# Which rows of an expert gather read both tables at once: two of eight slots instead of three

## The chip, the cores and the metric

The kernel runs on one core of a Trainium2 chip. The metric is the device time of one execution in microseconds. Before the change it took 1530.04 us, the median of three runs (1529.01 to 1530.32).

## The reference, cut to what matters

Two transformer blocks run over 256 tokens with 1024 features, in float32. The part that the change touches is the last one, an expert layer (PEER): per token 8 heads choose 16 of 16384 experts each, and each chosen expert has one row of 1024 numbers in table U and one in table V.

```python
best, pos = lax.top_k(cand, K)            # K = 16, for each of 8 heads
idx = jnp.take_along_axis(cand_idx, pos, axis=-1)
g = jax.nn.softmax(best, axis=-1)
u = expert_u[idx]
v = expert_v[idx]
act = jax.nn.gelu(jnp.einsum('td,thkd->thk', xt, u))
return jnp.einsum('thk,thkd->td', (g * act).astype(xt.dtype), v)
```

So each token needs 128 rows of U, a dot product with each, a weight from the GELU of that dot, and the weighted sum of 128 rows of V. Where the GELU comes out as exactly zero, the row of V is not needed.

## The kernel before

The 256 tokens are two blocks of 128, one token per partition. The kernel walks through `ROWS` = 256 *rows*: row `i` is, for the 128 tokens of block `i // 128`, one chosen expert each. A row is fetched by indirect DMAs that GpSimd issues, from indices in `idx`: 128 descriptors, one table row per partition. `SLOTS` = 8 buffers `UV[0..7]` of 2048 columns hold the rows; row `i` uses slot `i % 8`. The slots lie in the tiles `attn` (slots 0, 1, 2, 5) and `late` (slots 3, 4, 6, 7). I call eight rows in a line a round.

There are two ways to fetch a row, and `JOINT` says which slot uses which:

- A **joint** slot takes U and V in one DMA of 8 KB per token from the table `expert_uv` (L650), a side by side copy of both that the kernel makes earlier on the same queue.
- A slot that reads **apart** takes U first (L657, 4 KB per token). After the weight of the row is known, VectorE makes a second index list `idx_v` (`pick_row`, L2489 and L2494) in which every token with weight zero gets an index beyond the table; such a token's row is skipped. Then GpSimd fetches V with it (L667). This happens `V_LAG` = 6 rows after the U of the same row, so `row_v(i - 6)` stands behind `row(i)` in GpSimd's program.

For each row the work then goes: VectorE takes the dot of U with the token (`row_dot`, L2480), ScalarE takes the GELU (L1694) and the weight (L1698), and spreads the weight on a diagonal 128x128 matrix (L1687) in the tile `wrg`, and TensorE adds diagonal times V to the sum in PSUM in two matmuls of 512 columns, each of which the trace counts as two (L1246 in the unrolled parts, L1283 in the loops). A joint row is spread and weighed at its own step `i`; a row read apart is spread at step `i + 7` and weighed at step `i + 8` (`weighed_at`, `spread_at`).

What each DMA waits for on GpSimd, in program order, is this. The DMA of a joint row waits until TensorE has weighed the row that was in the slot before (`row_used`). The DMA of U waits only for the dot of that earlier row (`dot_ready`). The DMA of V waits for the new index list (`rows_picked`) and for `row_used` of the slot's earlier row. GpSimd's queue is in order, so one wait holds all that stands behind it. The last eight rows (from `LAST_FROM` = 248) are all read jointly; those whose slot otherwise reads apart go to other tiles that are idle by then (`LAST`), and their diagonals to `wig`.

Beside this, in the rounds up to about row 80, TensorE still makes the queries and scores of later heads, and VectorE takes the top 16 of each head in parts spread between the dots (L2383 to L2451).

Of the kernel before, what the change touches and what calls it, by code (L numbers as in the profile page):

```python
# [26 lines left out]
D = 1024  # L27
# [20 lines left out]
UNDER_WAY = 3  # L48
SLOTS = 8

JOINT = (1, 4, 7)
LAST_FROM = ROWS - SLOTS
V_LAG = 6
NO_ROW = float(1 << 20)
# [129 lines left out]
def two_blocks(nc, wstream, x_t, mem_t, cols, const, head_gains, c_rows, positions, w_krope, w_uq, w_ukv,  # L184
               w_rg, w_ig, sub_keys, w_ada, expert_u, expert_v, out):
    with ExitStack() as ctx:
        def sb(name, shape, dt=F32):
            return ctx.enter_context(nc.sbuf_tensor(name, shape, dt))
# [6 lines left out]
        def sem(name):  # L195
            return ctx.enter_context(nc.semaphore(name))
# [5 lines left out]
        XN = sb("XN", [P, KC, T])  # L202
# [27 lines left out]
        mid = sb("mid", [P, 8 * 259 + 4 * 768])  # L230
# [4 lines left out]
        ada = sb("ada", [P, 2 * D])  # L235
# [15 lines left out]
        latw = sb("latw", [P, 2 * MH * QKH + MH * 128])  # L251
# [55 lines left out]
              for t, s in ((attn, 0), (attn, 2), (attn, 3), (late, 0), (late, 1), (attn, 1), (late, 2), (late, 3))]  # L307
        apart = [k for k in range(SLOTS) if k not in JOINT]
        LAST = dict(zip(apart, [MEM[:, :, :].rearrange("p c t -> p (c t)"), X[:, :, :].rearrange("p c t -> p (c t)"),
                                XN[:, :, :].rearrange("p c t -> p (c t)"), ada[:, :], latw[:, 0:2 * D]]))  # L310
        tk = SQ[:, :, :].rearrange("p c t -> p (c t)")
        TK2, CAND, CAND2 = (tk[:, a * T:(a + 1) * T] for a in range(1, 4))
        small = tk[:, 1024:1536]
# [85 lines left out]
        row_landed = [sem(f"row_landed{k}") for k in range(SLOTS)]  # L399
        v_landed = [row_landed[k] if k in JOINT else sem(f"v_landed{k}") for k in range(SLOTS)]  # L400
        tokens_marked, rows_picked = sem("tokens_marked"), sem("rows_picked")
# [79 lines left out]
        def separate(rows):  # L481

            return rows // SLOTS * (SLOTS - len(JOINT)) + sum(k not in JOINT for k in range(rows % SLOTS))

        def joint(i):
            return i % SLOTS in JOINT or i >= LAST_FROM

        def place(i):
            return LAST[i % SLOTS] if i >= LAST_FROM and i % SLOTS not in JOINT else UV[i % SLOTS]

# [87 lines left out]
        def _(gp):  # L578
# [55 lines left out]
            def row(i):  # L634
# [11 lines left out]
                at = bass.IndirectOffsetOnAxis(ap=idx[:, n % 3, k:k + 1], axis=0)  # L646
                if s in JOINT:
                    if i >= SLOTS:
# [2021 lines left out]
```

## Time and profile before

| | |
|---|---|
| median of 3 runs | 1530.04 us |
| the profiled execution | 1530.01 us |
| its span, first to last instruction | 1528.3 us |
| TensorE busy | 1401.7 us (92%) |
| VectorE busy | 1169.1 us (76%) |
| ScalarE busy | 777.6 us (51%) |
| GpSimd busy | 498.6 us (33%) |
| DMA of the software queue | 396.41 MB, 70.4% of 16 engines |
| mean granted TensorE clock | 0.979 |

The profile lists for each engine its busy time, for each group of instructions their number and mean, and what ended the idle time before them. A releaser called "issue" means that the profile shows nothing that the engine waited for; "remote" is a releaser that it could not name. The DMA share is the mean busy share of the core's 16 DMA engines. The first expert row is issued at 881.0 us and the last instruction ends at 1528.3 us.

### The profile page before, as it was taken

How to read it: one execution, taken by the hardware profiler on the slowest of the kernel's cores; microseconds unless marked ns; L12 is line 12 of the kernel's file. 1: busy time of each engine (PE TensorE's matmuls, PEld its weight loads, DVE VectorE, ACT ScalarE, POOL GpSimd, SP SyncE). 2: the span in 40 equal slices, each digit the busy share in tenths (PEclk: the TensorE clock that was granted, in tenths of full speed). 3: DMA queues.
4: the chain of work that ended last, by engine and by line, in shares of the span. 5: the costliest groups of instructions: out<-in, count | busy, mean ns of one | idle time of the engine just before them, and what ended most of it. 6: DMA issues, size and time to landing. Idle time of an engine off the chain costs nothing.

```text
span 1528.3 us, 24332 instructions
## 1 busy us (share of the span) xinstructions
PE 1401.7 (92%) x7668; PEld 1042.6 (68%) x7668; DVE 1169.1 (76%) x2780; ACT 777.6 (51%) x1804; POOL 498.6 (33%) x600
## 2 busy tenths in 40 slices
PE   9999999999999999999999988989888778887887
PEld 8888899898888999998989964444433333333333
DVE  6667988887769888788897688776687767777664
ACT  6656544456566444476963435444444443444433
POOL 1111011111111111111110055666666666666662
PEclk9999999999999999999999999999999999999999
DMA  9999899999998999999999579999999999999997
GB/s 350 346 340 338 275 409 399 389 402 338 354 329 329 383 397 411 382 364 321 352 350 340 174 273 335 376 376 344 366 370 378 379 352 383 381 366 386 366 394 307
DMA packets 141595, 542.67 MB, mean 355 GB/s; under 512 B 22655, under 2 KB 22799, under 8 KB 128064
## 3 DMA queue, kind: packets, MB, share of 16 engines
q0 software_dynamic: 101904, 396.41, 70.4%
q1 hardware_dynamic: 39168, 142.97, 25.1%
q10 hardware_dynamic: 432, 2.19, 0.4%
q8 instruction: 44, 0.72, 0.2%
q14 instruction: 47, 0.39, 0.1%
HBM read 576.08 MB, written 135.27 MB: 465 GB/s over the span
## 4 chain that ended last, share of the span: by engine, by line
PE 34%; DVE 15%; DMA 13%; issue 8%; ACT 5%; POOL 3%; another core or an unknown queue 2%; POOLq 0%; DVEq 0%; ACTq 0%
PE PS L1246 4%; DMA attn<-expert_uv,idx 4%; PE PS L742 4%; DMA late<-expert_uv,idx 4%; DVE attn L2480 3%; PE PS L731 3%; PE PS L722 3%; DMA ada<-w_ada 3%; PE PS L727 3%; DVE late L2480 3%; PE PS L748 2%; PE PS L1283 2%; PE PS L1204 1%; PE PS L771 1%
## 5 line engine op out<-in xcount | busy, mean ns | idle before, releaser
L1349 ACT ACTIVATE early_splits<-ring 128x1024 fp32r<-128x1024 f32 x166 | 175.3, 1056 | 90.8 <-PE PS L742 71.9
L1775 DVE TENSOR_TENSOR early_splits<-ring,early_splits 128x1024 fp32r<-128x1024 f32 x166 | 202.5, 1221 | 23.5 <-ACT early_splits L1349 23.1
L2480 DVE CUSTOM_DVE_ANT_0 late<-late,PS 128x1024 f32<-128x1024 f32 x126 | 153.1, 1215 | 56.5 <-DMA late<-expert_uv,idx 40.4
L1283 PE MATMUL PS<-late,wrg 128*128 128x512 f32 x288 | 147.6, 642 | 51.5 <-issue 31.1
L1694 ACT ACTIVATE gel<-dot 128x1 f32<-128x1 f32 x256 | 51.3, 201 | 271.5 <-DVE dot L2480 168.2
L2480 DVE CUSTOM_DVE_ANT_0 attn<-attn,PS 128x1024 f32<-128x1024 f32 x125 | 151.8, 1214 | 43.1 <-DMA attn<-expert_uv,idx 26.2
L1283 PE MATMUL PS<-attn,wrg 128*128 128x512 f32 x288 | 140.7, 626 | 14.9 <-issue 9.3
L1283 PEld LDWEIGHTS PS<-late,wrg 128*128 128x128 f32 x288 | 54.4, 198 | 135.1 <-issue 101.5
L667 POOL DMA_INDIRECT attn<-expert_v,idx_v x93 | 93.3, 1003 | 117.5 <-DVE idx_v L2494 41.5
L1246 PE MATMUL PS<-late,wrg 128*128 128x512 f32 x208 | 101.9, 618 | 24.3 <-ACT wrg L1687 17.2
L1283 PEld LDWEIGHTS PS<-attn,wrg 128*128 128x128 f32 x288 | 57.4, 204 | 95.3 <-issue 84.1
L657 POOL DMA_INDIRECT attn<-expert_u,idx x93 | 87.7, 943 | 103.0 <-DVE idx L2451 75.0
L1246 PE MATMUL PS<-attn,wrg 128*128 128x512 f32 x208 | 97.1, 600 | 5.6 <-issue 5.3
L593 POOL DMA_DIRECT2D expert_uv<-expert_v x49 | 27.1, 552 | 229.8 <-DMA expert_uv<-expert_u 218.3
L987 PE MATMUL PS<-product_split,early_splits 128*128 128x256 f32 x344 | 96.7, 281 | 1.7 <-DVE early_splits L1775 1.7
L991 PE MATMUL PS<-product_split,early_splits 128*128 128x256 f32 x344 | 97.3, 283 | 0.0
L992 PE MATMUL PS<-product_split,early_splits 128*128 128x256 f32 x344 | 97.1, 282 | 0.0
L1687 ACT ACTIVATE wrg<-con,wts 128x128 f32<-128x128 f32 x248 | 88.8, 392 | 8.4
L593 POOL DMA_DIRECT2D expert_uv<-expert_u x49 | 27.0, 552 | 199.1 <-DMA expert_uv<-expert_v 198.2
L1349 ACT ACTIVATE late_split<-ring 128x1024 fp32r<-128x1024 f32 x65 | 68.6, 1055 | 44.0 <-PE PS L742 33.2
L1246 PEld LDWEIGHTS PS<-late,wrg 128*128 128x128 f32 x208 | 38.9, 194 | 74.9 <-issue 74.5
L1775 DVE TENSOR_TENSOR late_split<-ring,late_split 128x1024 fp32r<-128x1024 f32 x65 | 79.2, 1219 | 6.9 <-ACT late_split L1349 6.8
(451 smaller groups left out, 3348.7 us busy)
## 6 DMA issues: line engine op xcount, KB each, us to landing
ring<-wstream SPq DMA_DIRECT2D x258, 512.0 KB, 9.0
expert_uv<-expert_u POOLq DMA_DIRECT2D x64, 1024.0 KB, 14.2
expert_uv<-expert_v POOLq DMA_DIRECT2D x64, 1024.0 KB, 16.3
ada<-w_ada POOLq DMA_DIRECT2D x32, 512.0 KB, 10.4
late<-w_ada POOLq DMA_DIRECT2D x16, 512.0 KB, 14.1
late<-wstream SPq DMA_DIRECT2D x4, 512.0 KB, 10.3
attn<-expert_u,idx POOLq DMA_INDIRECT x93
attn<-expert_v,idx_v POOLq DMA_INDIRECT x93
```

The costliest lines, as they stand in the source:

```text
L657: gp.indirect_dma_start(UV[s][:, 0:D], None, expert_u, at).then_inc(row_landed[s], 16)
L667: gp.indirect_dma_start(UV[s][:, D:2 * D], None, expert_v, bass.IndirectOffsetOnAxis(ap=idx_v[:, s:s + 1], axis=0), bounds_check=NKEYS * N ...
L742: mm = pe.matmul(PS[:, bank, :].rearrange("p (s t) -> p s t", s=2), hi_of(u)[:, k * P:(k + 1) * P], x[:, :, k, :], start=(k == 0), stop=(k ...
L987: mm = pe.matmul(out_o, whi, FH[:, par, :], start=first and o % 2 == 0, stop=False, skip_group_check=True)
L991: pe.matmul(out_o, wlo, FH[:, par, :], start=False, stop=False, skip_group_check=True)
L992: mm = pe.matmul(out_o, whi, FL[:, par, :], start=False, stop=last, skip_group_check=True)
L1246: mm = pe.matmul(PS[:, 2 * b + g, :], diagonal(r), place(r)[:, D + g * 512:D + (g + 1) * 512], start=r == first_weighed[b], stop=r == last ...
L1283: mm = pe.matmul(PS[:, 2 * (first // (8 * EXPK)) + g, :], DIAG[:, m, :], UV[m][:, D + g * 512:D + (g + 1) * 512], start=False, stop=False, ...
L1349: act.activation(hi_of(u), raw(u), ACT.Copy).then_inc(hi_ready, 1)
L1687: act.activation(diagonal(i), ident, ACT.Copy, scale=wts[:, i % 8:i % 8 + 1]).then_inc(diag_ready, 1)
L1775: ve.tensor_tensor(lo_of(u), raw(u), hi_of(u).bitcast(F32), ALU.subtract).then_inc(units_begun, 1)
L2480: ve.tensor_tensor_reduce(row, row, H2N[n // 8], 1.0, 0.0, ALU.mult, ALU.add, dot[:, n % 2, k:k + 1]).then_inc(dot_ready, 1)
```

## The change

The joint slots become 1 and 5, where they were 1, 4 and 7. So slots 4 and 7 now read U and V apart, and slot 5, which read apart, now reads jointly. One more slot of eight reads apart. The last eight rows need one more place of their own, and it is the tile `mid`.

```diff
-JOINT = (1, 4, 7)
+JOINT = (1, 5)
...
         apart = [k for k in range(SLOTS) if k not in JOINT]
         LAST = dict(zip(apart, [MEM[:, :, :].rearrange("p c t -> p (c t)"), X[:, :, :].rearrange("p c t -> p (c t)"),
-                                XN[:, :, :].rearrange("p c t -> p (c t)"), ada[:, :], latw[:, 0:2 * D]]))
+                                XN[:, :, :].rearrange("p c t -> p (c t)"), ada[:, :], latw[:, 0:2 * D], mid[:, 0:2 * D]]))
```

The order of GpSimd's DMAs in one round before, from behind a joint row of slot 1 to the V of slot 2 (the next entry is the joint row of slot 1 again). L650 is a joint read, L657 a read of U, L667 a read of V:

```order
L667 DMA late<-expert_v,idx_v 128x1024
L657 DMA attn<-expert_u,idx 128x1024
L657 DMA late<-expert_u,idx 128x1024
L667 DMA attn<-expert_v,idx_v 128x1024
L650 DMA late<-expert_uv,idx 128x2048
L667 DMA late<-expert_v,idx_v 128x1024
L657 DMA attn<-expert_u,idx 128x1024
L657 DMA late<-expert_u,idx 128x1024
L667 DMA attn<-expert_v,idx_v 128x1024
L650 DMA late<-expert_uv,idx 128x2048
L657 DMA attn<-expert_u,idx 128x1024
L667 DMA attn<-expert_v,idx_v 128x1024
```

With the joint row that follows, that is 3 joint reads, 5 of U and 5 of V: 13 DMAs. The same engine now, from behind a joint row of slot 5 to the V of slot 6 (the next entry is the joint row of slot 5 again):

```order
L667 DMA late<-expert_v,idx_v 128x1024
L657 DMA late<-expert_u,idx 128x1024
L667 DMA attn<-expert_v,idx_v 128x1024
L657 DMA late<-expert_u,idx 128x1024
L657 DMA attn<-expert_u,idx 128x1024
L667 DMA attn<-expert_v,idx_v 128x1024
L650 DMA attn<-expert_uv,idx 128x2048
L667 DMA late<-expert_v,idx_v 128x1024
L657 DMA attn<-expert_u,idx 128x1024
L667 DMA late<-expert_v,idx_v 128x1024
L657 DMA late<-expert_u,idx 128x1024 x2
L667 DMA late<-expert_v,idx_v 128x1024
```

With the joint row that follows, that is 2 joint reads, 6 of U and 6 of V: 14 DMAs. The joint reads now stand four rows apart, where they stood three, three and two apart.

TensorE at the end of its program before, from the fourth of the rows 248 to 255 on (each entry is the weighing of one row; `wig` marks the last eight rows, `wrg` those before them):

```order
L1246 MATMUL PS<-late,wig 128x512 x2
L1246 MATMUL PS<-attn,wrg 128x512 x2
L1246 MATMUL PS<-ada,wig 128x512 x2
L1246 MATMUL PS<-late,wrg 128x512 x2
L1246 MATMUL PS<-latw,wig 128x512 x2
L1246 MATMUL PS<-late,wig 128x512 x2
```

These are rows 252, 245, 253, 246, 254, 255. Now:

```order
L1246 MATMUL PS<-late,wrg 128x512 x2
L1246 MATMUL PS<-ada,wig 128x512 x2
L1246 MATMUL PS<-attn,wig 128x512 x2
L1246 MATMUL PS<-late,wrg 128x512 x2
L1246 MATMUL PS<-latw,wig 128x512 x2
L1246 MATMUL PS<-late,wrg 128x512 x2
L1246 MATMUL PS<-mid,wig 128x512 x2
```

These are rows 244, 252, 253, 246, 254, 247, 255. Row 244 and row 247 are now weighed eight steps later than before, and row 245 is weighed at its own step, ahead of this piece.

## Rows read from the trace of the kernel before

**Rows 1.** Busy time by stretch (us, busy us of each engine with instructions, TensorE clock, DMA).
```profile
core 0: us, PE busy (x) PEld busy (x) DVE busy (x) ACT busy (x) POOL busy (x), PEclk, DMA share, GB/s
880.00:1060.00 180.00, 159.02 (x481) 88.97 (x480) 139.15 (x464) 79.58 (x247) 106.95 (x112) 0.96 0.92 340
1060.00:1100.00 40.00, 36.81 (x106) 19.07 (x105) 28.90 (x95) 17.54 (x57) 25.39 (x27) 1.00 0.97 365
1100.00:1500.00 400.00, 322.14 (x694) 132.24 (x693) 289.08 (x885) 167.12 (x541) 259.93 (x269) 0.95 0.98 377
```
**Rows 2.** DMA view, 1100 to 1500 us: packets by size.
```profile
DMA packets 38873, 150.85 MB, mean 377 GB/s; under 512 B 10183, under 2 KB 10183, under 8 KB 30746
```
**Rows 3.** GpSimd's instruction groups, 1100 to 1500 us.
```profile
L667 POOL DMA_INDIRECT attn<-expert_v,idx_v x63 | 63.2, 1003 | 70.5 <-DVE idx_v L2494 22.4 <-issue 19.2 <-remote 13.8
L657 POOL DMA_INDIRECT attn<-expert_u,idx x60 | 56.5, 942 | 18.3 <-issue 16.5 <-DVE dot L2480 0.9 <-PE PS L1283 0.6
L667 POOL DMA_INDIRECT late<-expert_v,idx_v x41 | 41.4, 1011 | 17.8 <-issue 11.6 <-PE PS L1283 6.3
L650 POOL DMA_INDIRECT late<-expert_uv,idx x41 | 38.4, 937 | 14.2 <-issue 11.0 <-PE PS L1283 2.9 <-PE PS L1246 0.3
L657 POOL DMA_INDIRECT late<-expert_u,idx x40 | 37.5, 937 | 12.2 <-issue 11.9 <-DVE idx_v L2494 0.3
L650 POOL DMA_INDIRECT attn<-expert_uv,idx x21 | 20.4, 969 | 6.4 <-issue 5.8 <-PE PS L1283 0.3 <-DVE idx_v L2494 0.3
```
**Rows 4.** GpSimd's waits, 1100 to 1500 us (total us, times, longest).
```profile
POOL attn L667 <- DVE idx_v L2494: 22.4, 9, 3.5
POOL attn L667 <- remote: 13.8, 5, 3.5
POOL attn L667 <- PE PS L1283: 10.9, 6, 3.5
POOL late L667 <- PE PS L1283: 6.3, 3, 3.2
POOL attn L667 <- PE PS L1246: 4.1, 1, 4.1
POOL late L650 <- PE PS L1283: 2.9, 4, 1.9
```
**Rows 5.** Timeline of one row's picking and of GpSimd's spacing, 1303 to 1306 us.
```profile
1303.53 0.15 DVE L2489 TENSOR_SCALAR no_row<-wts 128x1 f32<-128x1 f32 x1
1303.78 0.16 DVE L2494 TENSOR_TENSOR idx_v<-no_row,idx 128x1 uint32<-128x1 f32 x1
1303.86 0.42 DVE L2407 MAX8 best<-SQ 128x8 f32<-128x256 f32 x1
...
1303.94 0.99 POOL L667 DMA_INDIRECT late<-expert_v,idx_v  x1 [0.30 <-PE PS L1283]
...
1305.24 0.94 POOL L657 DMA_INDIRECT attn<-expert_u,idx  x1 [0.30 <-issue]
```
**Rows 6.** DMA view of 1470 to 1500 us: packets.
```profile
DMA packets 2786, 11.67 MB, mean 389 GB/s; under 512 B 702, under 2 KB 702, under 8 KB 2022
q0 software_dynamic: 2784, 11.65, 99.2%
```
**Rows 7.** The same view of 1170 to 1200 us.
```profile
DMA packets 2982, 11.25 MB, mean 375 GB/s; under 512 B 764, under 2 KB 764, under 8 KB 2454
q0 software_dynamic: 2981, 11.24, 98.4%
```
**Rows 8.** The chain that ended last, pieces around one round and at the end.
```profile
1302.70 7.21 DMA attn<-expert_uv,idx
...
1336.37 7.25 DMA late<-expert_uv,idx
...
1513.40 9.69 PE PS L1246 x22
```

## The prediction

> **What bounds the kernel now.** I read the busy time by stretch first. The expert rows run from 881 us to the end, and from 1100 to 1500 us the 16 DMA engines are busy for 98% of the time at 377 GB/s, while VectorE is busy for 289 of 400 us and TensorE for 322 [rows 1]. So in this stretch the gather is held by the bytes in the first place. From 880 to 1060 us it is less so: the DMA share is 0.92, and TensorE, which still makes queries there, is busy for 159 of 180 us [rows 1].
>
> The second view is GpSimd's groups, since GpSimd issues every one of these DMAs. From 1100 to 1500 us it issues 269 [rows 1]. The six groups of rows 3, with three more DMAs of the last rows, are busy for about 259 us, 0.94 us for a read of U or a joint read and 1.00 us for a read of V. A further 0.30 us lies before each even when nothing is waited for [rows 5], 269 x 0.30 = 80.7 us. That leaves 400 - 259.9 - 80.7 = 59.4 us in which it really waits. The stretch holds 60 + 40 reads of U, 41 + 21 joint reads [rows 3] and the three of the last rows: 165 rows, 20.6 rounds of eight, 19.4 us a round. So **a round now is 19.4 us**: 16.5 us in which GpSimd can't issue faster, and 2.9 us of waiting. GpSimd is only 15% away from being the bound itself, and this is where the change puts its extra work.
>
> The third view is what these 2.9 us wait for [rows 4], always with 0.30 us per time taken off. For TensorE (a slot not yet weighed): 24.2 - 14 x 0.30 = 20.0 us, 0.97 a round. For the index list: 22.4 - 2.7 = 19.7 us, 0.96 a round. For a releaser that the profile can't name: 13.8 - 1.5 = 12.3 us, 0.60 a round. The rest, some 7.4 us or 0.36 a round, has no name. The waits stand almost all ahead of a read of V. In the chain the pieces around them are a joint read that takes 7.2 us to land [rows 8]; the dots come in row order, so a late joint row holds the index lists behind it. Such a wait is back-pressure: GpSimd had run ahead, and the DMA queue was full meanwhile.
>
> **The change, part by part.** Rows 0 to 247 are 31 rounds; the last one is all joint before and after, so what follows counts 31 times.
>
> *Bytes.* Slots 4 and 7 now read apart, and slot 5 jointly, so one row more per round skips the V of tokens with weight zero. How many tokens that is comes from the packets [rows 2]. Of 4 KB there are 30746 - 10183 = 20563; 100 reads of U take 12800 of them and the early half of the output 128, so 7635 belong to the 104 reads of V, 73 tokens of 128. A row that changes to reading apart thus saves 55 x 4096 bytes = 0.225 MB, which at 377 GB/s [rows 1] is **0.60 us a round**. That is the upper bound of the gain. Two 4 KB packets could cost more than one of 8 KB. To bound that I compare two stretches at a full queue. From 1470 to 1500 us 764 packets of 8 KB make 54% of the bytes and the rate at a full queue is 11.67 MB / (30 us x 0.992) = 392 GB/s [rows 6]. From 1170 to 1200 us it is 528 packets, 38%, and 11.25 / (30 x 0.984) = 381 GB/s [rows 7]. So 16 points of share go with 2.9%. The change takes the share from 44% (8127 of the packets in rows 2) to about 30%, so by this slope 2.5% of the rate, 0.47 us, is given back and 0.13 us a round remains. Other pairs of stretches differ as much without any difference in share, so I take nearly the whole saving, 0.55 us, and keep 0.13 for the range. The DMA engines alone would then allow a round of about 18.85 us.
>
> *GpSimd.* A round has 14 DMAs for 13: one joint read goes (0.94 + 0.30 us), a read of U (0.94 + 0.30) and one of V (1.00 + 0.30) come [rows 3, 5], **1.3 us more a round**, 17.8 us for 16.5. If it still had to wait for the whole 2.9 us, a round would be 20.7 us. It need not, because much of that waiting exists only as GpSimd is early. The two stretches meet here: 17.8 us of issue beside 18.85 us of transfer leave 1.05 us a round for waits that are not back-pressure.
>
> *Waits that change place.* The U reads of slots 4 and 7 now wait for the dot of the old row only, no longer for TensorE; that frees them by several us. Their V reads take over the wait for TensorE, six rows later, and wait for the index list as well. Behind each such read stand the U read of the next row and everything after it. Slot 5 goes the other way. I give these moves nothing net.
>
> *VectorE.* One more pair of L2489 and L2494 a round takes 0.33 us from 1303.53 to 1303.86 [rows 5]. VectorE is idle for 28% of the stretch [rows 1], so the cost is nothing; if that cover is gone it is 31 x 0.33 = 10 us. *ScalarE and TensorE* do as much as before; rows 4 and 7 of a round are spread and weighed eight steps later.
>
> *The end.* TensorE works without a break from row 252 on, 22 matmuls in 9.69 us [rows 8], 0.44 us each. From the weighing of row 252 to the end the order has six rows before and six after, so nothing; row 244 now stands just ahead of it, 1.8 us at most if it is not hidden by the wait for the dot. I take nothing.
>
> *The sum.* The waits for TensorE come mostly from TensorE being 80% busy and from its lower clock (0.95 in the mean, so stretches at 1.2 GHz), and not from the DMAs being behind. I expect these 0.97 us and the unnamed 0.36 us to stay, while the waits for the index list and the unknown releaser go, as GpSimd is no longer early. A round is then 17.8 + 0.97 + 0.36 = 19.13 us, **0.27 us less**. From 1060 to 1500 us there are 22 such rounds, 5.9 us. In the nine before them TensorE binds as well, and I count half, 1.2 us. Together 7.1 us of the profiled 1530.01 us, which is also the median within 0.03 us: 1522.9, and with a little of the tail's 1.8 us against it **1523.5 us**. The DMA share in 1100 to 1500 us should then be near 0.97.
>
> **A rule that speaks against it.** The trace shows 269 DMAs in 400 us [rows 1], 1.49 us apart, with the engines at 98%: several are in flight, and no fixed time per transfer is paid on the path. The Trainium skill, *DMA: Bandwidth & Descriptors*, section "Anatomy of one DMA — SWDGE (gpsimd) path", fits the time of one such DMA as about 2.0 us plus its bytes at 436 GB/s. By that, an estimate from the page, a joint read is 4.4 us and the pair that replaces it 3.2 + 2.7 = 5.9 us, 1.5 us a round and 45 us in all. The row shows the spacing of two DMAs to be shorter than that fixed part, so it overlaps here, and I follow the row; the rule's way is the last rival below.
>
> **The rivals.**
> *Bytes alone decide.* All of the 2.9 us is back-pressure and shrinks as far as it must. For it: the DMA share stays at 98% through every one of these waits. Against it: waits for TensorE of up to 4.1 us [rows 4], and a GpSimd that can refill the queue only by 1 us a round. It gives 22 x 0.60 + 9 x 0.30 = 15.9 us, 1514.
> *Nothing measurable.* Either the smaller packets give the saving back (22 x 0.13 = 3 us, 1527), or the waits that stay come to just what is freed: 17.8 + 1.6 = 19.4 us. It gives 1527 to 1533. Results within 0.2%, 3.1 us, are what a measurement of this kernel can't tell from no change.
> *GpSimd's issue becomes the bound, slower.* At the reads of V GpSimd stands in order behind the index list or TensorE, and catches up too slowly afterwards. It decides as soon as more than 1.6 of the 2.9 us stay. With the unnamed releaser's 0.60 us staying too, a round is 19.73 us, 22 x 0.33 = 7.3 us more; with the index list's 0.96 us as well, 20.7 us, 22 x 1.3 = 29 us. The first nine rounds have slack on GpSimd (107 us busy and 112 x 0.30 = 34 us of 180 [rows 1]) and add nothing. It gives 1537, in the extreme 1559. For it: thirteen of the fourteen gaps between DMAs would be at the minimum, and the six reads of V a round are six chances to stand.
> *Transfers cost by their number.* One more at 1.49 us a round is 31 x 1.49 = 46 us, 1576. The same sort of time comes from the skill's fit.
> *The change does nothing it says* can be set aside: the order of GpSimd's DMAs shows 14 a round.
>
> **How the numbers follow.** The forecast, 1516 to 1527: 0.35. Bytes alone, below 1516: 0.20. Nothing measurable, 1527 to 1533: 0.18. GpSimd's issue, above 1533: 0.25. By number: 0.02. So faster 0.55, same 0.18, slower 0.27. The range reaches from 1510, the bytes' 1514 with some of the present idle DMA time won too, to 1541, past the first figure of the slower rival; outside are its extreme and the rule, near 0.15. For the cases on the faster side alone it would be 1510 to 1527.
>
> **What would show it.** In the profile after: 186 reads of V and 186 of U where there were 155 and 155; some 7 MB less on the software queue; GpSimd with 31 x 1.3 = 40 us more of issue and 45 to 50 us less of waiting; the waits for the index list nearly gone, those for TensorE as before; a DMA share of 0.96 to 0.98. A share at 0.98 with GpSimd's waits at 1 us a round means that bytes decided. The forecast is wrong if the share falls under 0.95 with the waits for the index list still there, or if the last TensorE block starts later against the last DMA.

## The result, and the profile after

The changed kernel takes 1568.82 us in the median of nine runs (1565.01 to 1577.7), beside 1530.7 us for the kernel before on the same chips. The ratio is 1.0252, 95% interval 1.0231 to 1.0274: 38 us slower. One of the ten executions of the kernel before took 3482.66 us; neither the median nor the ratio rests on it. The prediction had 1523.5 us, in a range up to 1541.

The busy time by stretch of the changed kernel, with the columns of [rows 1] (us, busy us of each engine with its instructions, TensorE clock, DMA share, GB/s):

```profile
880.00:1060.00 180.00, 155.37 (x476) 87.01 (x475) 138.90 (x470) 78.18 (x241) 111.81 (x115) 0.97 0.90 320
1060.00:1100.00 40.00, 35.59 (x101) 19.46 (x101) 27.98 (x95) 16.59 (x55) 26.33 (x27) 0.96 0.93 328
1100.00:1500.00 400.00, 314.26 (x642) 129.80 (x641) 277.37 (x892) 154.88 (x503) 259.41 (x268) 0.90 0.92 339
```

Beside [rows 1], the DMA share from 1100 to 1500 us fell from 0.98 to 0.92 and the rate from 377 to 339 GB/s, while GpSimd issued 268 DMAs in the 400 us where it had issued 269. That is the thing to see: GpSimd puts out the same number of DMAs in the same time, and a round now has 14 of them instead of 13. 268 / 14 = 19.1 rounds in 400 us, 20.9 us a round; before it was 19.4 us. In the first rounds, up to 1100 us, where TensorE still makes queries, it went from 20.5 to 21.5 us (139 DMAs at 13 a round and 142 at 14, from the first expert row on). So some ten rounds cost 1.0 us each and the other 21 cost 1.5 us, some 40 us in all. From the first expert DMA to the last the changed kernel needs 662.4 us where it needed 624.2 (881.6 to 1544.0 us, before 881.0 to 1505.2), 38.2 us more.

The same stretch by GpSimd's groups (line engine op, count, busy us, mean ns, idle us before them and what ended it), the counterpart of [rows 3]:

```profile
L667 POOL DMA_INDIRECT late<-expert_v,idx_v x76 | 76.1, 1001 | 50.8 <-issue 25.9 <-PE PS L1283 14.6 <-DVE idx_v L2494 8.5
L657 POOL DMA_INDIRECT late<-expert_u,idx x78 | 73.8, 947 | 23.8 <-issue 19.5 <-DVE dot L2480 2.4 <-PE PS L1283 1.2
L667 POOL DMA_INDIRECT attn<-expert_v,idx_v x38 | 38.3, 1007 | 39.3 <-remote 11.9 <-DVE idx_v L2494 10.5 <-issue 7.9
L650 POOL DMA_INDIRECT attn<-expert_uv,idx x38 | 36.4, 957 | 11.6 <-issue 11.0 <-remote 0.3 <-DVE idx_v L2494 0.3
L657 POOL DMA_INDIRECT attn<-expert_u,idx x38 | 35.7, 940 | 11.6 <-issue 10.1 <-DVE dot L2480 0.9 <-PE PS L1283 0.6
```

The durations are those of before. Reckoned as in the prediction, without 0.30 us per DMA, GpSimd waited for 400 - 259.4 - 80.4 = 60.2 us, where it had waited for 59.4 us. Per round that is 3.1 us beside 2.9 us. The prediction had 1.33 us here. Nor did the named waits go as forecast. The counterpart of [rows 4] (total us, times, longest):

```profile
POOL late L667 <- PE PS L1283: 14.6, 7, 3.4
POOL attn L667 <- remote: 11.9, 4, 3.3
POOL attn L667 <- DVE idx_v L2494: 10.5, 4, 3.8
POOL late L667 <- DVE idx_v L2494: 8.5, 4, 4.0
POOL attn L667 <- PE PS L1283: 7.2, 3, 3.6
```

The index list and the releaser without a name still hold the V reads for 30.9 us, beside 36.2 us before. With 0.30 us per time taken off, that is 27.3 us or 1.4 us a round, where the prediction had nothing and before had 1.56 us.

The bytes were saved as forecast. The software queue of the whole run, from the page of the changed kernel:

```profile
q0 software_dynamic: 106368, 388.99, 69.2%
```

388.99 MB, against 396.41 MB before: 7.4 MB less. They bought nothing. Of the signs that the prediction named, 186 reads of U and 186 of V are there, and so is its sign of being wrong: a DMA share under 0.95 with the waits for the index list still there.

### The profile page after: what moved, and what is told of

It reads as the page before. It is cut to its first block, busy times and chain, and to the rows that moved or that the text cites. A ratio compares the mean times of both kernels' runs of the same rounds, so it can differ in the third digit from the quotient of the medians.

```text
span 1568.3 us, 24516 instructions
## 1 busy us (share of the span) xinstructions
PE 1418.2 (90%) x7668; PEld 1050.4 (67%) x7668; DVE 1176.0 (75%) x2842; ACT 775.8 (49%) x1804; POOL 531.3 (34%) x631
## 3 DMA queue, kind: packets, MB, share of 16 engines
q0 software_dynamic: 106368, 388.99, 69.2%
q1 hardware_dynamic: 39168, 142.97, 24.3%
## 4 chain that ended last, share of the span: by engine, by line
PE 41%; DVE 15%; DMA 9%; issue 8%; ACT 4%; another core or an unknown queue 3%; POOL 2%; DVEq 0%; POOLq 0%; ACTq 0%
PE PS L1246 7%; PE PS L1283 6%; DMA attn<-expert_uv,idx 5%; PE PS L742 4%; PE PS L731 3%; PE PS L722 3%; PE PS L727 3%; DMA ada<-w_ada 3%; DVE attn L2480 3%; DVE late L2480 3%; PE PS L748 2%; PE PS L771 1%; PE PS L873 1%; PE PS L987 1%
## 5 line engine op out<-in xcount | busy, mean ns | idle before, releaser
L1283 PE MATMUL PS<-attn,wrg 128*128 128x512 f32 x288 | 160.6, 700 | 79.5 <-issue 53.7
L1775 DVE TENSOR_TENSOR early_splits<-ring,early_splits 128x1024 fp32r<-128x1024 f32 x166 | 202.6, 1221 | 24.3 <-ACT early_splits L1349 23.9
L1283 PEld LDWEIGHTS PS<-attn,wrg 128*128 128x128 f32 x288 | 59.5, 217 | 170.5 <-issue 134.7
L667 POOL DMA_INDIRECT late<-expert_v,idx_v x124 | 124.4, 1003 | 98.4 <-issue 34.4
L1283 PE MATMUL PS<-late,wrg 128*128 128x512 f32 x288 | 136.2, 615 | 2.0 <-ACT wrg L1687 1.5
L657 POOL DMA_INDIRECT late<-expert_u,idx x124 | 117.4, 947 | 39.9 <-issue 32.3
L1246 PE MATMUL PS<-attn,wrg 128*128 128x512 f32 x208 | 103.4, 633 | 28.6 <-issue 14.3
L1283 PEld LDWEIGHTS PS<-late,wrg 128*128 128x128 f32 x288 | 57.9, 202 | 81.0 <-issue 77.3
L1246 PE MATMUL PS<-late,wrg 128*128 128x512 f32 x208 | 99.8, 618 | 5.3 <-issue 5.3
L1246 PEld LDWEIGHTS PS<-attn,wrg 128*128 128x128 f32 x208 | 39.8, 200 | 81.7 <-issue 81.6
L657 POOL DMA_INDIRECT attn<-expert_u,idx x62 | 58.8, 949 | 93.3 <-DVE idx L2451 74.7
```

Source lines behind the costliest of these rows:

```text
L657: gp.indirect_dma_start(UV[s][:, 0:D], None, expert_u, at).then_inc(row_landed[s], 16)
L667: gp.indirect_dma_start(UV[s][:, D:2 * D], None, expert_v, bass.IndirectOffsetOnAxis(ap=idx_v[:, s:s + 1], axis=0), bounds_check=NKEYS * N ...
L1246: mm = pe.matmul(PS[:, 2 * b + g, :], diagonal(r), place(r)[:, D + g * 512:D + (g + 1) * 512], start=r == first_weighed[b], stop=r == last ...
L1283: mm = pe.matmul(PS[:, 2 * (first // (8 * EXPK)) + g, :], DIAG[:, m, :], UV[m][:, D + g * 512:D + (g + 1) * 512], start=False, stop=False, ...
L1775: ve.tensor_tensor(lo_of(u), raw(u), hi_of(u).bitcast(F32), ALU.subtract).then_inc(units_begun, 1)
```

## The experiments

All ratios below are to the kernel before on the same chip, with their 95% intervals. The kernel before itself drifted between 1528.9 and 1538.6 us from chip to chip, so only ratios are compared. The changed kernel's own is 1.0252.

**Is it TensorE?** In the changed kernel TensorE's granted clock fell from 0.95 to 0.90, and no named releaser held GpSimd's V reads for longer than TensorE (the lines above). So the first rival to GpSimd's issue was TensorE falling behind. Both kernels with half of its work, and with it half of the output, left out in the loops:

```diff
-                        for g in range(2):
+                        for g in range(1):
                             mm = pe.matmul(PS[:, 2 * (first // (8 * EXPK)) + g, :], DIAG[:, m, :],
```

> The kernel before, but the loops over the expert rows (L1283) weigh only the first 512 of the 1024 columns: half of TensorE's work there is left out, and with it half of the output. Theory I (GpSimd's issue: 14 DMAs a round at 1.27 us plus some 3 us of waits that are not back-pressure set the round): TensorE has no part, 1525 to 1531. Theory T (TensorE: it falls behind, at its lower clock, and frees slots late): before, it costs a little only, so 1515 to 1530.

> The changed kernel with the same half of TensorE's work left out in the loops. Theory I: as the changed kernel, 1563 to 1572. Theory T: most of the 38 us go, 1545 or less, since a row takes 0.9 us instead of 1.7 and the slots come free at once after the dot.

Measured: 0.9976 (0.9954 to 0.9998) for before, 1.0189 (1.0143 to 1.0236) for the changed kernel. Half of TensorE's matmuls are worth 0.6% by the medians and 1.3% at the far ends of the two intervals, not the 2.5% of the change. TensorE's clock fell meanwhile, to 0.76 from 1100 to 1450 us, so its busy time fell only from 273 to 207 us; but GpSimd's waits for TensorE ahead of its V reads fell from 21.3 to 6.3 us there. Theory T, that TensorE is the main cause, falls. GpSimd's waits did not vanish, they moved: those for the index list grew from 18.7 to 33.9 us, and all together are 3.0 us a round beside 3.2. VectorE's waits in the changed kernel with half of the work, 1100 to 1450 us (total us, times, longest):

```profile
DVE idx_v L2494 <- remote: 43.5, 14, 5.6
```

With TensorE out of the way VectorE stands 14 times, 3.1 us each, ahead of the index list; in the changed kernel as it is, it does so 8 times, 19.5 us in all.

**Is it TensorE's clock?**

```diff
                     for m in range(SLOTS):
+                        if first == 9 * EXPK and m in JOINT:
+                            for _ in range(2):
+                                pe.matmul(PS[:, 4, 0:T], ident, ones, start=True, stop=True)
```

> The changed kernel with two small matmuls (128x256, result unused) ahead of each joint row on TensorE in the last loop, rows 144 to 247, thirteen rounds, so that TensorE does not stand still as long before it. Theory T with the clock as cause: the granted clock in 1250 to 1500 us rises from 0.90 to 0.95 or more and the time falls by 8 us or more, to 1560 or less. Theory T without the clock, or theory I: no gain, 1566 to 1575.

Measured: 1.0203 (1.0156 to 1.0251), and the clock from 1100 to 1500 us was 0.93 where it was 0.90. The ratio is 0.5% lower, but its interval reaches over that of the changed kernel, so the times alone can't tell a gain of 8 us from none. The trace of one execution speaks against a gain: GpSimd issued 269 DMAs from 1100 to 1500 us, where it had issued 268, so the rounds are as long as they were. The clock did not reach the 0.95 that the test was meant to give, which makes it a weak test by itself. The stronger one is the run before it: with half of TensorE's work and a clock of 0.76, lower than any other here, the changed kernel was no slower (1.0189).

**Is it the place of the joint rows?**

```diff
-JOINT = (1, 5)
+JOINT = (1, 4)
```

> JOINT = (1, 4): the number of DMAs and bytes of the changed kernel, slots 1 and 4 joint, 7 and 5 apart, so the joint rows stand three and five apart instead of four and four. Theory I: the number decides, 1563 to 1573. Theory P (the place of the joint rows decides, not their number): nearer to 1530 than to 1568. Theory T: five rows behind one joint row, so the same or worse, 1565 to 1580.

Measured: 1.0311 (1.0257 to 1.0366), 1578 us at before's 1530. That is above the range of theory I and inside that of theory T. The place may have some weight, 0.6%, though the intervals of the two places overlap. The number of DMAs is the same and both places are slower than before by 2.5% or more; the run without one V read, below, has joint slots 1 and 5 and 13 DMAs a round, and is as fast as before.

**The issue alone.** The kernel before got one more DMA a round whose indices all lie beyond the table:

```diff
...
+            gp.memset(no_rows[:], 1 << 20).then_inc(no_rows_set, 1)
+            gp.wait_ge(no_rows_set, 1)
             for i in range(ROWS):
                 row(i)
                 if i >= V_LAG:
                     row_v(i - V_LAG)
+                if i % SLOTS == 3 and i < LAST_FROM:
+                    if i >= SLOTS:
+                        gp.wait_ge(nothing_landed, 16 * (i // SLOTS))
+                    gp.indirect_dma_start(nothing[:, 0:16], None, expert_v.rearrange("n (a b) -> (n a) b", b=16),
+                                          bass.IndirectOffsetOnAxis(ap=no_rows[:, 0:1], axis=0),
+                                          bounds_check=NKEYS * NKEYS - 1, oob_is_err=False).then_inc(nothing_landed, 16)
```

> The kernel before with one more indirect DMA on GpSimd in each of 31 rounds, all of whose indices lie beyond the table, so that it moves no row. Nothing waits for it but the next one of its kind. Theory I (GpSimd can't issue more per round; its waits of about 3 us a round do not shrink when it is busier): 31 x 1.3 = 40 us more, 1563 to 1575. Theory D (the DMA engines or the place of the slots decide): 1530 to 1540.

Measured: 1.0242 (1.0208 to 1.0276). A DMA that moves nothing costs as much as the whole change. The reverse, the changed kernel without the V read of slot 7, so that this slot is weighed with old data:

```diff
                 s = i % SLOTS
-                if joint(i):
+                if joint(i) or s == 7:
                     return
...
-                    ve.wait_ge(v_landed[s], 16 * (i // SLOTS))
+                    if s != 7:
+                        ve.wait_ge(v_landed[s], 16 * (i // SLOTS))
...
-                pe.wait_ge((row_landed if joint(r) else v_landed)[r % SLOTS], 16 * (r // SLOTS + 1))
+                pe.wait_ge((row_landed if joint(r) or r % SLOTS == 7 else v_landed)[r % SLOTS], 16 * (r // SLOTS + 1))
...
-                        pe.wait_ge(v_landed[m], turn * 16 + 16 * (r // SLOTS + 1))
+                        pe.wait_ge((row_landed if m == 7 else v_landed)[m], turn * 16 + 16 * (r // SLOTS + 1))
```

> The changed kernel without the read of V for slot 7 (work left out: an eighth of the rows are weighed with old data). 13 DMAs a round as before, and about 0.3 MB less per round. Theory I: 31 x 1.3 = 40 us less than the changed kernel, 1524 to 1534. Theory D (position of slots, landing of joint rows): still 1550 or more.

Measured: 0.9978 (0.9958 to 0.9998). Taking one DMA a round away brings the time back to that of before. Its DMA engines then run at 345 GB/s from 1100 to 1500 us, far below before's 377, with the same time: the rate of bytes did not hold the kernel before either. The two runs together carry the argument, since one adds and one removes the suspect. The same empty DMA in the changed kernel, 15 a round:

> The changed kernel with the same empty DMA once a round, 15 in all. By T = n x 1.27 + 3 us: another 40 us, ratio to before 1.050 to 1.056. If the pauses are in truth a wait that can be filled: the added DMA would now eat them, ratio 1.03 or less.

Measured: 1.0509 (1.0479 to 1.0539). Nothing of it was absorbed.

**Bytes alone.** `NO_ROW = 0` reads every token's V, in either kernel:

```diff
-NO_ROW = float(1 << 20)
+NO_ROW = 0.0
```

> NO_ROW = 0 in the kernel before: every token's V is read, none skipped. Five rows of eight read 55 rows of 4 KB more, 1.13 MB a round, 3.0 us at 377 GB/s: 93 us more, ratio 1.06.

> NO_ROW = 0 in the changed kernel: the bytes of a round are then the same as in all_before, and only the 14th DMA differs. If each of the two bounds acts by itself (a round is the longer of 8.39 MB / 377 GB/s = 22.2 us and 14 x 1.49 = 20.9 us): the same time as all_before within 5 us. If the 14th DMA costs its 1.3 us on top of the bytes: 40 us more than all_before.

Measured: 1.021 (1.019 to 1.023) and 1.0272 (1.0243 to 1.0302). The first expectation was three times too large, because it took 377 GB/s for the full rate. Its counterpart for the changed kernel is the stronger fact: six rows of 55 x 4 KB, 1.35 MB a round more, changed nothing that can be told from noise (1.0272 beside 1.0252, with overlapping intervals). Of the two forecasts for it neither came exactly: on one chip it took 7.5 us more than the kernel before with every V read, and not 40 us, so with a full queue the 14th DMA costs little. Busy time and DMA view of the changed kernel with every V read, 1100 to 1450 us:

```profile
1100.00:1450.00 350.00, 272.08 (x567) 112.89 (x566) 250.59 (x804) 136.60 (x443) 228.66 (x237) 0.91 1.02 407
```

```profile
DMA packets 34280, 142.42 MB, mean 407 GB/s; under 512 B 3806, under 2 KB 3806, under 8 KB 29992
```

407 GB/s, where the changed kernel has 337 in the same time. This is what a full queue carries here.

**Where do the bytes take over?**

```diff
-JOINT = (1, 5)
+JOINT = (1, 3, 5, 7)
```

> JOINT = (1, 3, 5, 7): four joint slots, 12 DMAs a round, 0.23 MB a round more than the kernel before. If GpSimd's issue were the only bound: 31 x 1.3 = 40 us less than before. If the DMA engines take over as soon as the issue no longer binds (98% busy before): 31 x 0.6 = 18 us more than before, a ratio near 1.012.

> JOINT = (1, 2, 4, 6, 7): five joint slots, 11 DMAs and about 7.7 MB a round. By number a round would be 11 x 1.27 + 3 = 17 us, by bytes 7.7 MB / 407 GB/s = 19.0 us. So the bytes should bind now, and the time be 31 x 0.5 = 15 us above four joint slots: ratio to before 0.985 to 0.995. If the number still binds: 0.965 or less.

Measured: 0.9816 (0.9797 to 0.9834) for four joint slots, 1503.47 us, and 0.985 (0.980 to 0.990) for five, 1518.28 us on a slower chip. Four joint slots beat both kernels, by 29 us against before on that chip, less than the 40 us that the issue alone would give. The intervals of four and five overlap. The busy time of the two, 1100 to 1450 us, in that order:

```profile
1100.00:1450.00 350.00, 284.69 (x634) 112.87 (x632) 263.43 (x785) 155.72 (x493) 218.41 (x228) 1.00 1.02 406
```

```profile
1100.00:1450.00 350.00, 279.31 (x615) 107.96 (x613) 256.13 (x749) 154.76 (x482) 194.74 (x201) 1.00 1.01 408
```

228 DMAs at 12 a round are 19.0 rounds of 18.4 us; 201 at 11 a round are 18.3 rounds of 19.2 us. Both run at the 406 to 408 GB/s of the full queue. With five, the bytes bind: there is one DMA a round less and the round is longer. Read in this order, the same stretch of nine kernels gives:

| kernel | DMAs a round | round, us | GpSimd's waits a round, us | GB/s |
|---|---|---|---|---|
| five joint slots | 11 | 19.2 | 5.2 | 408 |
| four joint slots | 12 | 18.4 | 3.3 | 406 |
| before | 13 | 19.4 | 2.9 | 374 |
| before, every V | 13 | 20.8 | 4.4 | 406 |
| changed, no V for slot 7 | 13 | 19.4 | 3.0 | 344 |
| changed | 14 | 20.9 | 3.2 | 337 |
| before, one empty DMA | 14 | 20.9 | 3.2 | 345 |
| changed, every V | 14 | 20.7 | 3.0 | 407 |
| changed, one empty DMA | 15 | 22.1 | 2.9 | 317 |

The round is 350 us times the DMAs a round over the DMAs issued; the waits are 350 us less GpSimd's busy time and 0.30 us per DMA, per round. Where the rate is under 400 GB/s a round is the DMAs times about 1.27 us plus 3 us, whatever the bytes; with every V read and 13 DMAs the bytes set it instead, and GpSimd's waits grow to 4.4 us. With 12 or 14 DMAs and a full queue both limits lie close together.

**Why do the 3 us stay?** Three edits and an empty train of DMAs, none of which settled it. First, the V read one row later (`V_LAG = 7`):

> The changed kernel with V_LAG = 7: the read of V stands one row later in GpSimd's order, so the dot, the weight and the index list of its row have one row more time. Theory W (the waits come from a window of six rows that is too short for the way from U's issue to the index list; a longer one removes them): the 3 us of waits a round fall to under 1.5, 1540 to 1555. Theory I with waits that have another cause: 1563 to 1575.

> The kernel before with V_LAG = 7. Theory W: the waits fall and the DMA engines bind at 98 to 99%: 1522 to 1530. Theory I: no change, 1528 to 1534, or slower if the later V then holds TensorE.

Measured: 1.0184 (1.015 to 1.0218) and 0.9947 (0.992 to 0.9973). A gain of 0.7 and 0.5%. GpSimd's waits went only from 3.2 to 2.7 us a round in the changed kernel, and stayed at 2.9 us in the kernel before. Part of them moved from the V reads to the joint reads (L650), which then waited for `row_used`. Theory W holds for a small part.

Second, does GpSimd pause by itself?

```diff
...
+            for a in range(48):
+                if a >= 4:
+                    gp.wait_ge(nothing_landed[a % 4], 16 * (a // 4))
+                gp.indirect_dma_start(nothing[:, a % 4, :], None, expert_v.rearrange("n (a b) -> (n a) b", b=16),
+                                      bass.IndirectOffsetOnAxis(ap=no_rows[:, 0:1], axis=0),
+                                      bounds_check=NKEYS * NKEYS - 1, oob_is_err=False).then_inc(nothing_landed[a % 4], 16)
```

> The kernel before with 48 indirect DMAs that move no row, issued on GpSimd in the 75 us in which it is idle ahead of the first expert row (each waits only for the one four before it). It measures the issue alone. Theory R (GpSimd itself pauses for some 3 us after every 13 to 17 indirect DMAs, whatever they wait for): three such pauses, 48 x 1.49 = 72 us. Theory L (the pauses come from the loop of landing, dot, weight and index list): none, 48 x 1.3 = 62 us. The time stays within 5 us of the kernel before.

A single execution: 1549.3 us, with the kernel before at 1532.66 us. The train took 87 us and not 62, since its first DMAs waited up to 12.7 us for the landing of others and some of its earlier DMAs held GpSimd for up to 2.0 us, so it ended 8 us after the moment when the first row could have gone out; the rest of the 17 us I did not follow up. Its last part bears on the question. GpSimd's timeline there, first and last of 21 DMAs in a row:

```profile
862.02 0.99 POOL L640 DMA_INDIRECT nothing<-expert_v,no_rows  x1 [1.13 <-DMA nothing<-expert_v,no_rows]
863.31 1.00 POOL L640 DMA_INDIRECT nothing<-expert_v,no_rows  x1 [0.30 <-issue]
...
888.14 1.00 POOL L640 DMA_INDIRECT nothing<-expert_v,no_rows  x1 [0.31 <-issue]
```

26.1 us for 20 steps, 1.31 us each, and not one pause. Theory R, a pause every 13 to 17 DMAs, is not what this stretch shows. It also says what the empty DMAs of the runs above cost. At most four are under way here and they keep a pace of 1.31 us, so the queue by itself takes them at least that fast; the 37 us that 31 of them cost the kernel before, 1.2 us each, are what GpSimd's issue of them takes.

Third, the index list made before the dot of the next row and not behind it, which leaves the DMAs as they are:

```diff
                     row_dot(n * EXPK + k)
-                    if n or k:
-                        pick_row(n * EXPK + k - 1)
...
+                    pick_row(n * EXPK + k)
                     if n == 9 and k == 8:
```

> The changed kernel, with the index list of a row made before the dot of the next row instead of behind it, so that it doesn't wait for the next row to land; no DMA is added or moved. Theory L (the pauses of 3 us a round come from the way U's issue, landing, dot, weight, index list, V's issue, which is longer than the six rows that GpSimd issues meanwhile): the way gets some 2.4 us shorter, the pauses fall to 1 us or less, 31 x 2 = 60 us or, as far as other waits take over, at least 20 us less: 1550 or less. Theory N (some pause of about 3 us belongs to every round whatever the way): 1563 to 1573.

> The same in the kernel before. Theory L: a round of 16.5 us of issue and bytes of 7.3 MB / 407 GB/s = 18 us is possible: 1495 to 1520. Theory N: 1528 to 1534 times the drift of this chip, ratio 0.995 to 1.005.

> The same with JOINT = (1, 3, 5, 7). There the DMA engines are already at 406 GB/s and full, so by either theory little is left: ratio to before 0.975 to 0.985, where it was 0.9816 without it.

Measured: 1.0312 (1.0255 to 1.0369), 1.0084 (1.0059 to 1.0109) and 1.0032 (1.0001 to 1.0063). The kernel before and the one with four joint slots are slower than without the edit (1.0032 beside 0.9816, where 0.975 to 0.985 was expected); for the changed kernel the intervals overlap, at 1.0312 beside 1.0252. VectorE's longest waits in the changed kernel with it, 1100 to 1450 us:

```profile
DVE no_row L2489 <- issue: 27.3, 44, 3.2
DVE no_row L2489 <- ACT wts L1698: 23.4, 28, 4.3
```

VectorE now stood 72 times ahead of L2489, 50.7 us, where it had stood 5 times, 8.6 us. L2489 reads the weight that ScalarE makes, and 23.4 us are put down to that. In this stretch VectorE's other waits shrank as much, and the round did not get longer: GpSimd issued 236 DMAs for 234. The time went in the first rounds, 104 DMAs from 880 to 1060 us for 115; there VectorE's waits for the weight grew from 19.1 to 43.2 us. Theory L falls in this form: the waits of GpSimd did not shrink (3.0 us a round beside 3.2), and VectorE lost time elsewhere.

Last, the two edits that had each been faster, together:

> JOINT = (1, 3, 5, 7) with V_LAG = 7, the two edits that were each faster. Four joint slots are already held by the bytes (406 GB/s), so V_LAG should add little: ratio to before 0.978 to 0.984.

Measured: 0.9787 (0.9759 to 0.9815), 1496.09 us, the fastest of all here. Its interval overlaps with that of four joint slots alone.

## Why the prediction was wrong

**What bounds the kernel** was the first misreading. It took a DMA share of 98% [rows 1] as a full queue. The share is busy time of packets and not a share of what the engines can carry: at a full queue they moved 406 to 408 GB/s with a share of 1.01 to 1.02, and before had 377. So the byte term, 0.60 us a round, was the price of something that didn't bind. The 7.4 MB were saved, and the term was worth nothing.

**The GpSimd term** was sized right (14 DMAs for 13, 1.3 us, and the durations stayed) and was placed wrongly. The step that failed is the sentence that the waits for the index list and for the unnamed releaser, 1.56 us a round, would go because GpSimd would no longer be early. They were taken for back-pressure from a full queue. They stayed: 1.4 us a round from these two, and of all waits together 3.1 us a round after, 2.9 before, and 2.9 with a fifteenth DMA. What the sum should have been: 17.8 + 2.9 = 20.7 us a round, 31 x 1.3 = 40 us, close to the 38 us measured. This sum stood in the prediction as the extreme of the rival "GpSimd's issue becomes the bound", 1559 with the first nine rounds counted as free, and outside the stated range. They were not free: up to 1100 us a round grew by 1.0 us.

**The bound of the smaller packets** (0.47 us given back) misread its two stretches. [Rows 6] and [rows 7] differ in rate because they differ in the bytes per DMA at a fixed pace of DMAs, 22 in each 30 us, and not because a 4 KB packet is dearer: the changed kernel with every V read moved 407 GB/s, the one with five joint slots 408.

**Waits that change place, VectorE, ScalarE**: nothing net was right as far as the runs can tell; the empty DMA, which moves none of the rows' own waits, costs as much as the change. **TensorE's waits** were forecast to stay and did, but they are not the cause: with half its work they came back under other names. **The end** was put at nothing, with 1.8 us at most: from the last expert DMA's issue to the last instruction it is 24.3 us for 23.1.

**The rule that speaks against it.** The trace had 1.49 us from DMA to DMA, and the prediction gave transfers that cost by their number 0.02. That rival's 1576 is 7 us above the measured time; the extreme of the issue rival, by the mechanism that the runs bear out, is 10 us below it, and that rival had 0.25. The count by itself holds: in all kernels of the table with 13 or more DMAs a round and the bytes not at their limit GpSimd issued 234 to 238 in 350 us. The fit in the Trainium skill, *DMA: Bandwidth & Descriptors*, section "Anatomy of one DMA — SWDGE (gpsimd) path", gave an estimate of 45 us for the change, beside 38 measured. Its fixed part is described as completion time, though, and what binds here is 1.0 us of GpSimd and 0.30 us between two DMAs, plus the waits; the number agrees better than the mechanism.

**What is shown and what is open.** Shown is that the number of indirect DMAs sets the round in both kernels, by adding one (1.0242), adding another (1.0509) and taking one away (0.9978). Excluded as the main cause of the 38 us are TensorE's work, its clock, the bytes and the placement; each of the first and the last may have a share of half a per cent. Open is what makes up the 3 us of waits per round. They appear under whichever wait comes last, at TensorE, at the index list, or at L2494, where by the program VectorE waits for the landing of the slot's earlier V (the profile calls this releaser "remote"). No edit here removed them, and none gave the index list a second buffer, which would take this last wait away.

## What to carry to other kernels

When a queue issues in order and its instructions with their gaps fill 85% of the time, as here, treat it as the bound, even if its waits look like back-pressure from a busy resource: count its instructions first, and test by adding an empty one. Judge whether DMA engines are full by the bytes per second against a stretch that is known to be full, not by their busy share. Here that meant fewer and larger gathers: four joint slots of eight, which read more bytes, are 1.8% faster than three.

## What the runs showed of the hardware

In these kernels an indirect DMA of 128 descriptors held GpSimd for 0.94 us in the reads without a bounds check (L650, L657) and 1.00 us in those with one (L667), in the median, plus 0.30 us to the next. The empty ones, with every index out of range, took 1.00 us and 0.30 us as well. The gather carried 406 to 408 GB/s over 350 us on one core. The Trainium skill, *DMA: Bandwidth & Descriptors*, section "Specifications", gives about 358 GB/s as the HBM limit per core, half of what it gives for a stack that two cores share. With one core at work the runs went beyond that figure, and the measurement decides; no run here has a second core at work.
